# Re-timing ScalarE's rescales, query selections and LayerNorm steps in the second part of a fused decoder layer

### Which function is being tuned?

```
h    = rmsnorm(x, norm_g)
proj = h @ w_in            # a_val a_gate a_z | q k v b_z | c_b c_c c_x c_z | gates
u    = conv31(a_val * sigmoid(a_gate)) + bias
u    = silu(layernorm(u));         y_a = (u * silu(a_z)) @ w_a_out
o    = (softmax(q1 k1) - lam * softmax(q2 k2)) v        # causal, 4 heads
o    = rmsnorm(o, subln_g) * 0.8..;  y_b = (o * silu(b_z)) @ w_b_out
yc   = c_b * conv3(c_c * c_x);     y_c = (yc * silu(c_z)) @ w_c_out
x    = x + (g_a*y_a + g_b*y_b + g_c*y_c) @ w_o;   out = rmsnorm(x, final_g)
```

### What was edited?

Four groups of edits, all to tables and to where a block stands in a slot. No instruction is added, removed or resized; who does it or when differs.

1. **Rescales** (`SCALE_LAGS`): head 1's unit 3 goes from slot 40 to 39; head 2's units 0, 2 and 4 go from slots 46, 48, 50 to 45, 47, 49.
2. **Selections**: ACT's go from slots 22, 30, 40 to 23, 31, 41, which are DVE's slots; DVE's now stand behind `combine` in the slot, not ahead of it.
3. **LayerNorm**: scale and shift slot 20 to 25, tanh 21 to 27, first product 24 to 29, second product 29 to 37, high part 31 to 39, low part 32 to 40.
4. **Low parts** (`VECTOR_LOS`): tile 31 (made in slot 29) and tile 39 (slot 37) go from DVE to POOL, tile 32 (slot 30) from POOL to DVE.

```diff
-VECTOR_LOS = (12, 14, 15, 16, 18, 19, 21, 25, 31, 39, 49, 55, 63, 65, 67, 69, 74, 75, 76, 77, 78, 79)
+VECTOR_LOS = (12, 14, 15, 16, 18, 19, 21, 25, 32, 49, 55, 63, 65, 67, 69, 74, 75, 76, 77, 78, 79)
...
-SCALE_LAGS = ((1, 3, 5, 7, 9), (1, 3, 5, 6, 7), (2, 3, 4, 5, 6), (1, 1, 1, 2, 3))
+SCALE_LAGS = ((1, 3, 5, 7, 9), (1, 3, 5, 5, 7), (1, 3, 3, 5, 5), (1, 1, 1, 2, 3))
...
-SELECT_AT = (FIRST + 3, 22, 30, 40)
-SELECTED_AT = (FIRST + 3, 23, 31, 41)
+SELECT_AT = (FIRST + 3, 23, 31, 41)
...
-LN_TANH_AT = LN_SUM_AT + 9
-LN_PROD_AT = LN_SUM_AT + 12
-LN_PROD2_AT = LN_SUM_AT + 17
-ZA_AT = LN_SUM_AT + 19
+LN_AFFINE_AT = LN_SUM_AT + 13
+LN_TANH_AT = LN_SUM_AT + 15
+LN_PROD_AT = LN_SUM_AT + 17
+LN_PROD2_AT = LN_SUM_AT + 25
+ZA_AT = LN_SUM_AT + 27
...
-                if s == LN_SPREAD_AT + 1:
+                if s == LN_AFFINE_AT:
                     act.wait_ge(ln_scaled, 1)
...
-                if s in SELECTED_AT:
-                    early_selected(SELECTED_AT.index(s))
                 for u in of_head_at(s, COMB_LAGS):
                     combine(*u)
+                if s in SELECT_AT:
+                    early_selected(SELECT_AT.index(s))
```

### What does the profiler show before the change?

The page is one execution under the profiler, slowest core; times in us unless marked ns, Lnnn a source line. Parts: engine busy times, 40 slices in busy tenths (PEclk is TensorE's granted clock), DMA queues, the critical chain, the costliest instruction groups (busy, mean ns, idle before and its releaser), DMA issues.

```text
span 510.8 us, 9106 instructions; the slowest of 8 cores (504.4 to 510.8 us)
## 1 busy us (share of the span) xinstructions
PE 475.1 (93%) x3356; PEld 447.2 (88%) x3356; DVE 331.3 (65%) x731; ACT 241.9 (47%) x468; POOL 217.5 (43%) x295
## 2 busy tenths in 40 slices
PE   0799999999999999999998799999898998999993
PEld 0788899998989999898997799999898997999982
DVE  1746437667686677653663587878887677655965
ACT  3644223333222333213566777657747655434542
POOL 3550403214050322012134576978683857746800
PEclk9999999999999999999999799999999998999998
DMA  7999895684939578434799888777675564355832
GB/s 231 337 256 233 273 196 181 151 241 122 262 94 214 156 174 235 129 83 114 174 240 296 235 266 202 249 228 235 240 180 209 165 209 148 124 164 166 263 110 82
DMA packets 43303, 100.42 MB, mean 197 GB/s; under 512 B 4031, under 2 KB 20799, under 8 KB 43259
## 3 DMA queue, kind: packets, MB, share of 16 engines
q1 hardware_dynamic: 43259, 99.83, 68.5%
HBM read 81.99 MB, written 17.83 MB: 195 GB/s over the span
## 4 chain that ended last, share of the span: by engine, by line
PE 67%; DVE 10%; ACT 7%; DMA 7%; issue 4%; POOL 3%; SPq 1%; DVEq 0%; ACTq 0%
PE PJ L735 18%; PE PJ L711 17%; PE PJ L724 16%; PE PJ L753 7%; DMA Wraw<-w_stream 4%; PE SC L873 2%; POOL Wp L1205 2%; DMA PB<-x_t 2%; ACT PB L1066 2%; ACT Wp L954 2%; DVE negm L1466 1%; PE TB L873 1%; DVE PB L1317 1%; DVE Y L1418 1%; DMA values<-PB 1%
## 5 line engine op out<-in xcount | busy, mean ns | idle before, releaser
L1205 POOL TENSOR_TENSOR Wp<-Wraw,Wp 128x256 fp32r<-128x256 f32 x176 | 134.8, 798 | 135.6 <-ACT Wp L954 135.6
L735 PE MATMUL PJ<-hT,Wp 128*128 128x256 f32 (+2 forms) x1032 | 138.4, 292 | 3.4 <-POOL Wp L1205 3.4
L735 PEld LDWEIGHTS PJ<-hT,Wp 128*128 128x128 f32 x1032 | 134.0, 191 | 5.2 <-POOL Wp L1205 4.2
L711 PE MATMUL PJ<-hT,WKV 128*128 128x256 f32 x768 | 94.4, 284 | 5.3 <-DVE hT L1349 3.7
L711 PEld LDWEIGHTS PJ<-hT,WKV 128*128 128x128 f32 x768 | 93.3, 191 | 6.4 <-issue 4.5
L724 PE MATMUL PJ<-WKV,hT 128*128 128x512 f32 x384 | 91.2, 396 | 0.0
L724 PEld LDWEIGHTS PJ<-WKV,hT 128*128 128x128 f32 x384 | 71.5, 188 | 16.2
L954 ACT ACTIVATE Wp<-Wraw 128x1024 fp32r<-128x1024 f32 x57 | 60.2, 1057 | 19.8 <-PE PJ L753 9.0
L1205 POOL TENSOR_TENSOR WKV<-Wraw,WKV 128x256 fp32r<-128x256 f32 x64 | 50.4, 819 | 19.8 <-ACT WKV L954 19.8
L1212 POOL TENSOR_TENSOR xst<-xst,nhalf 128x1 f32<-128x1 f32 x16 | 9.7, 605 | 104.6 <-DVE xst L1295 104.6
L1434 DVE SCALAR_TENSOR_TENSOR ACCS<-UA,col,ACCS 128x256 f32<-128x256 f32 x116 | 53.3, 514 | 0.0
(11 more groups left out here) (188 smaller groups left out, 627.4 us busy)
## 6 DMA issues: line engine op xcount, KB each, us to landing
Wraw<-w_stream SPq DMA_DIRECT2D x84, 512.0 KB, 5.6
PB<-x_rows SPq DMA_DIRECT2D x18, 512.0 KB, 8.7
PB<-x_t SPq DMA_DIRECT2D x16, 512.0 KB, 10.9
keys<-GT SPq DMA_DIRECT2D x64, 128.0 KB, 3.4
values<-PB SPq DMA_DIRECT2D x16, 512.0 KB, 4.7
WKV<-keys SPq DMA_DIRECT2D x16, 512.0 KB, 9.2
WKV<-values SPq DMA_DIRECT2D x16, 512.0 KB, 6.9
out<-PB SPq DMA_DIRECT2D x4, 256.0 KB, 2.1
```

Of the source, the lines that this page charges most:

```text
L711: mm = pe.matmul(pj(r)[:, 0:HALF], WKV[:, h, 1 if q == 2 else 0, k * P:(k + 1) * P], token_blocks(hT[:, 1 if q == 1 else 0, k, :], f), sta ...
L735: mm = pe.matmul(pj(r)[:, 0:NT * n], W[:, 1 if q == 2 else 0, k * P:(k + 1) * P], own_tokens(hT[:, 1 if q == 1 else 0, k, :], n), start=(k ...
L1205: a = pool.tensor_tensor(split_slot(w)[:, 1, cols_], raw(w)[:, cols_], split_slot(w)[:, 0, cols_].bitcast(F32), ALU.subtract)
```

### What were the times without the change?

| | us |
|---|---|
| time, median of 3 runs | 513.09 (511.95 to 513.89) |
| time of the profiled execution | 512.57 |
| its span on the slowest core (core 2) | 510.8 |
| spans of cores 0 to 7 in it | 506.6, 508.8, 510.8, 508.1, 504.4, 508.0, 509.5, 508.4 |

### Faster or slower?

Run time went down by 1.2%.

The changed kernel takes 507.19 us (median of 4 runs, 506.68 to 509.28), the kernel before 513.49 beside it (511.95 to 515.7): ratio 0.988, 95% interval 0.986 to 0.990. The forecast was 508.6 (505.0 to 512.0). The profiled execution took 507.55, against the 508.2 of the sum.

A forecast was written before the change was run, and what follows sets the result against it. PE, busy 93% of the span, bounds the kernel, so gains come only from its idle or low-clock time. Terms sum to 4.4: 512.57 to 508.2 profiled; with the runs' median 0.5 higher, forecast 508.6 (505.0 to 512.0).

The forecast's parts named there:

- Own 23: PE's own work on tile 23: wait falls from 2.67 to 0.7, gaining 1.96; return to full clock gains 2.36.
- Own 28: PE's own work on tile 28: scale and shift in slot 25 make its split late, a new stall of 0.5.
- Rival B: Slots 25 to 30: ScalarE backs up at tile 28's split behind a rescale awaiting factors; slower, 517.5 us, chance 0.10.
- A's half-way stall: Tiles 23 and 28: stalls of some 1.5 each on PE, clock still falls once; 511.1 us, chance 0.18.
- Products, tiles 31, 32 and 39: Moved products and low parts are hidden by later use: 0 on core 2; 0.50 wait at tile 35 goes on other cores.
- Slot 43: PE's wait at `spread_o` stays, with DVE's end 0.2 later: a loss of 0.2.
- DVE holds the end anyway: Slot 43: DVE's selection waits for ACT's, so DVE's variance and `o_scale` come 0.2 later.
- Head 2's rescales: Wait of 1.30 at `turn` in slot 48 goes, gaining 1.30; a new stall of 0.4 at `sum_squares`.
- Slot 40: ACT about 1.6 later ahead of an exponential that waits for DVE anyway: a loss of 0.1.
- Core 2 stays the slowest: Core 2 still sets the time at 508.2, as core 6 gains about 4 on 509.5.
- Rival C: Slot 43: DVE comes through, the 1.41 wait goes, and tile 28 has no stall; 506.6 us, chance 0.18.
- Rival D: Whole kernel: work is the same and evenly late, stalls are only renamed; 512 to 513 us, chance 0.07.

The follow-up runs named there:

- Scale and shift put back: Changed kernel with LayerNorm's scale and shift back in slot 20 and tanh in slot 21; one run, 509.27 us.
- low parts alone: Kernel before with only the low parts of tiles 31 and 39 on POOL and tile 32 on DVE; 513.78 us, ratio 0.998.
- LayerNorm alone: Kernel before with only the LayerNorm steps at their later slots; 513.47 us, ratio 0.9973.
- the two last kernels: The kernels of low part late (509.62 us, ratio 0.989) and the last kernel (502.23 us, ratio 0.976).
- selection 3 early: Changed kernel with ACT's selection for head 3 back in slot 40, ahead of the exponential; one run, 508.73 us.
- low part late: Changed kernel with LayerNorm's low part alone moved on POOL from slot 40 to 46; 509.62 us, ratio 0.989.
- the last kernel: Changed kernel with LayerNorm's low part in slot 46, head 3's selection in slot 40 and its factors ahead of the output sums; 502.23 us, ratio 0.976.
- rescales alone: Kernel before with only the earlier rescales; 513.62 us, ratio 0.9969.
- selections alone: Kernel before with only the selections in their new places; 515.62 us, ratio 1.001.
- second profile: The changed kernel itself, unaltered, run again beside follow-up runs; 509.02 us, ratio 0.989 to the kernel before.
- LN products early: Changed kernel with LayerNorm's second product in slot 33, high part in 34, low part in 35; one run, 510.9 us.
- both early: Changed kernel with LayerNorm's second product, high and low part in slots 33 to 35 and ACT's head 3 selection in slot 40; 511.17 us, ratio 0.993.
- the same with head 3's factors: Kernel of both early with head 3's factors ahead of the output sums on DVE in slot 55; 506.4 us, ratio 0.984.

### Why was the prediction right, and where not?

- **Own 23** (1.96 + 2.36): right. Core 2 gained 1.99 of wait and 2.34 of length, the mean core 3.3, since own 23 was only 1.2 to 1.5 too long on most cores and not at all on core 5. Scale and shift put back brings the stall back.
- **Own 28** (-0.5): too dear. 0.16 on core 2, 0 to 0.16 elsewhere. Measured back from PE's readiness for own 28, the rescale runs 1.0 earlier than before and not 0.4, so tile 28's split is 1.0 late and not 1.6, within the slack of 1.1. Rival B's place is there, its wait is not; A's half-way stall neither.
- **Products, tiles 31, 32 and 39** (0 on core 2, 0.50 on others): the wait at own 35 went, as said. Slots 34 to 38 gave 1.2 on the mean core, of which low parts alone gives 0.6 and LayerNorm alone 1.1; the forecast credited too little there.
- **Slot 43** (-0.2): the step that failed, in size and in its reason. The wait grew by 0.5 on all cores, and I priced it without the clock, which three cores lost there for about 1.5 each (12.1 in slots 42 to 44, where the others take 10.6): the mean core lost 1.0. "DVE holds the end anyway" was only half of it, as rows of the kernel before show:

```profile
365.10 1.22 DVE L1466 TENSOR_REDUCE negm<-SC 128x2 f32<-128x1024 f32 x1
...
365.63 0.70 POOL L1247 TENSOR_TENSOR ost<-ost,nhalf 128x2 f32<-128x2 f32 x1
```

DVE's maximum ended at 366.32 and POOL's power at 366.33: POOL was as late as DVE already. I gave tile 43 on POOL a lead of 0.3 to 1.4; measured from PE's readiness for `spread_o` (365.77 before, 360.16 after) it ends 0.5 later, since LayerNorm's low part took 3.73 and not 2.81 and tile 42's low part, ahead of it, starts 0.9 later. DVE's maximum ends 0.4 later, with a selection of 1.92; my sum had kept the lesser figure, 1.42. The Trainium skill, SBUF — State Buffer, section Who interferes with whom, says that a DVE instruction with both inputs in SBUF contends with a GpSimd instruction that reads SBUF, as the selection and a low part do. The 1.92 agrees, as do the 1.95 and 1.92 of the two last kernels and 2.37 with selection 3 early, beside a LayerNorm low part of 4.18; but the growth of the wait does not hang on it, since with POOL free and the selection at 1.95 the wait was 1.34. That POOL's side lengthens as well (3.73) is in the rows too; that the loser waits a whole instruction is not, since the two instructions of the selection lost 0.5 in all, 1.0 with selection 3 early.
- **Head 2's rescales** (+1.30, -0.4 at `sum_squares`): the first right, 1.5 on the mean core; the second did not come (0.26 on one core of low part late, and nowhere else with the rescales moved). I held ACT in slots 47 and 48 to be no earlier, but ACT idles only 0.36 ahead of the exponential in slot 46 (3.85 before), and `o_square` still ends 0.9 ahead of `sum_squares` (1.2 before).
- **Slot 40** (-0.1): not to be seen apart.
- **Core 2 stays the slowest**: wrong. Up to its last stage it lost its clock twice before (own 23, slot 57) and not at all after; core 0 loses it twice now. The sum for core 2 was 4.4, and it gained 8.9, of which 1.5 is the fall at slot 57 that did not come and 0.6 lies ahead of slot 20, where nothing was changed. Core 0, 3.5 later there, ends last and gained 1.1. So that the sum's 508.2 comes so near to 507.55 is in part luck: core 2 gained twice the sum, and another core took its place at the end. Which core is late depends on such differences and on the clock's falls, of which I had counted only one.
- **Rival C** was right to look at slot 43, but the wait goes only when both engines are freed, which the last kernel does. Rival D is refuted: by name, size and clock, PE's waits shrank.

The slots 44 to 46 gave 0.7 that no step had. A wait of 0.40 ahead of `times_v` in slot 44, on all cores before, is gone; three of the groups alone shorten it, and its cause was not tried.

### What carries over to other kernels?

When PE waits for an engine that works through a list, read what stands ahead of the late instruction in that list, and move what has slack by the clock of its reader, not what is long. Before pricing a wait as unchanged, write down when each of its suppliers is done: with two late by the same amount, the trace names one, and freeing either gains little (here 0 and 0.5 of 1.88). Price edits together as well as alone, since a move can pay only where another edit has made its new slot free.

### What was not expected of the hardware?

**The same wait costs some cores their clock and others not.** Counted on the eight cores of each profile, falls to half of the granted clock right behind a PE wait:

| wait of PE | where | cores that fell |
|---|---|---|
| 1.24 to 1.44 | `spread_o` in before, rescales alone, low parts alone, low part late | 0 of 32 |
| 0.4 to 0.6, then 1.5 to 1.6 | `turn` in slot 42, then `spread_o` in LayerNorm alone, selections alone | 3, 5 of 8 |
| 1.81 to 1.90 | `spread_o` in after, its second profile, selection 3 early, scale and shift back | 3, 1, 4, 3 of 8 |
| 1.74 to 1.79, then 0.21 | slot 38 in LN products early, both early, the same with head 3's factors | 7, 2, 6 of 8 |
| 2.6 to 2.8 | own 23 in before, rescales, selections, low parts alone, scale and shift back | 7 of 8, 6 of 7, then 6, 5, 5 of 8 |
| 1.14, then 1.12 | slots 57 and 58 in before, after | 6, 3 of 8 |
| 1.14, then 1.12 | the same in ten other profiles | 0 to 7 of 8 |

What decides it on a core was not tried. A fall cost 1.1 to 2.4 at own 23 and about 1.5 in slot 43; behind slot 57, slots 54 to 72 take 64.9 without a fall and 66.4 to 68.0 with one. So one change of a wait from 1.41 to 1.88 is worth 0.5 on five cores and 2.0 on three. In the last kernel no core fell between 264 and 456 us, and its spans lie within 4.6 us of each other, against 7.3 after.
